# Delta-rule heads on one core: the inverse multiplied into keys and values of all chunks ahead of the walk, and two product groups per chunk in place of three

## The chip, the cores and the metric

The kernel runs on one core of one Trainium2 chip. The metric is the device time of one execution in microseconds, the median of several runs. Names of engines: PE multiplies matrices, DVE, ACT and POOL (GpSimd) work elementwise, SP issues transfers.

## What is computed

Two transformer blocks over 1024 tokens of width 1024, in fp32. The first mixes sliding-window attention with four gated delta-rule heads of width 128. The change touches only these heads. In each, over chunks of tokens (`C` of them), with `T` the inverse of a unit lower triangular matrix:

```
T = lax.linalg.triangular_solve(eye + L, eye, left_side=True, lower=True)
u = einsum('bhncs,bhnsd->bhncd', T, v_beta)
w = einsum('bhncs,bhnsd->bhncd', T, k_beta * jnp.exp(g)[..., None])
...
def step(state, inp):
    q_i, k_i, u_i, w_i, a_i, d_i = inp
    v_new = u_i - einsum('bhck,bhkv->bhcv', w_i, state)
    o = einsum('bhck,bhkv->bhcv', q_i, state) + einsum('bhcs,bhsv->bhcv', a_i, v_new)
    state = state * d_i[..., None, None] + einsum('bhck,bhcv->bhkv', k_i, v_new)
    return state, o
```

The reference uses chunks of 64 tokens, the kernel 8 chunks of 128 (`CH = 8`, `P = 128`), which gives the same result.

## The kernel before

Each engine has a program of its own, written out in order, and they meet at counting semaphores (`s["..."]`); `bump(h, per, k)` is the k-th count in head h. Nothing is reordered by a scheduler: the order of the rows of an engine is the order of the code.

Large weight products are done in split precision: activations and weights are each split in a high and a low part (`x_hi`, `x_lo`, `w_hi`, `w_lo`) and three passes are summed in `pairs`, each pass being two 128x512 matmuls per tile of 128 inputs. The function `fill` of a head runs such passes for the next head's projections (in the last head for the output projection), between the head's own small products, so that PE has work while DVE and ACT turn one small product into the operand of the next. In the walk `fill_scan(n)` issues n passes. A head gives 39 passes to its walk; the last head 22, of which most are two passes wide since its step is 7/4 of a tile (`output_part`), 38 in all.

A head (`dn_head(h)`, h = 0 to 3) runs so:

- convolution and SiLU of queries, keys, values; norms; decays. `A[0]`, `A[1]`: normalized queries and keys, features by tokens. `B[0]`: keys by tokens, scaled for the state update (DVE, semaphore `kd`). `B[2]`: the matrix to be inverted (DVE, eight operations at L2170), `B[3]`: the attention matrix.
- inversion by levels (small 32x32 and 64x64 products on PE, DVE between them): the result, transposed, is `TT = B[5]`. `scale(0)` and `scale(1)` on DVE make `A[5]` (queries) and `A[6]` (keys) times the decay. `A[7]`: values by tokens.
- the walk over the chunks (PE L1193 to L1211, DVE L2277 to L2297). Per chunk PE has three groups of products in fp32, with a wait for DVE ahead of each: keys times state (to `mid[:, 2]`) with queries times state; the inverse times the difference (to `mid[:, 3]`); the update product with the attention product. DVE between them subtracts (L2282, recorded at L1931), multiplies by beta (L2285) and updates the state (L2293). The `state` tile has four slices: 0 and 1 the state, 2 the difference, 3 the new values.
- beside the walk, `beside_scan(c, k)` gives DVE pieces of the next head: taps of its convolutions (L2063, L2068), evacuations of `pairs` (`dn_take`), gains.

ACT, as soon as tap 3 of the keys' convolution is done (`beside_scan(6, 0)`), runs `dn_in(h + 1)`: SiLU, then Square, then a load of the table set for logarithm and exponential (L1616), and then `dn_square(h)`, the square of the walk's output, whose sums PE takes after three more passes of fill (`dn_out_sums`, a product of `tmp` with ones). This order on ACT is the same for heads 0 to 2; the last head has no `dn_in` behind it.

Of the kernel before, what the change touches and what calls it, by code (L numbers as in the profile page):

```python
# [151 lines left out]
def build(nc, w_stream, w_up, w_down, x_t, p_t, params, pool_w, consts, att_masks, rope_cos, rope_sin, h_spill, h_ops,  # L152
          out_t):
    ctx = ExitStack()
    with ctx:
# [203 lines left out]

        OUT_ROWS = mid[:, 0:2, :].rearrange("p b (k t) -> p k b t", k=2)  # L360
        CHUNK_GAIN = stat[:, 72:72 + CH]
        LESS_SINK = stat[:, 88:88 + QH]

        ident = cst[:, C_IDENT:C_IDENT + P]
# [38 lines left out]
        def chunks(ap, n=CH):  # L403
            return ap.rearrange("p (c t) -> p c t", c=n)
# [100 lines left out]
        def bump(h, per, k):  # L505

            return h * per + k
# [205 lines left out]
        def _(pe):  # L713
            def mm(out, w, x, start, stop):
                return nc.tensor.matmul(out, w, x, start=start, stop=stop)  # L715
# [357 lines left out]
            def dn_head(h):  # L1073
# [20 lines left out]
                def fill_scan(n):  # L1094
                    for n in range(spent[0], spent[0] + n):
                        fill(18 + n // 3, passes=(n % 3,))
                    spent[0] = n + 1
# [21 lines left out]
                    ins = mm(mid23[:, c * P:(c + 1) * P], B[7][:, c * P:(c + 1) * P], tri, True, True)  # L1119
                ins.then_inc(s["g_psum"], 1)  # L1120
                fill(*{0: (3, 4), DN_H - 1: (3,)}.get(h, (2, 3)))
                pe.wait_ge(s["dn_exp"], bump(h, 4, 2))
                pe.wait_ge(s["dn_arg"], bump(h, 2, 2))
                pe.wait_ge(s["dn_act"], bump(h, 6, 6))
                if h:
# [10 lines left out]
                ins.then_inc(s["kq_psum"], 1)  # L1136
                fill(6)

                pe.wait_ge(s["kd"], bump(h, 1, 1))
                for c in range(CH):  # L1140
                    ins = mm(mid01[:, c * P:(c + 1) * P], A[1][:, c * P:(c + 1) * P], A[0][:, c * P:(c + 1) * P],
                             True, True)
# [37 lines left out]
                block_products(2, 2, 8 * SM, [(d - 1, block(Y_C, d), block(TT_C, d)) for d in (1, 3)], SM, s["p2_psum"])  # L1180
                fill_level(9)
                pe.wait_ge(s["t_new"], bump(h, 8, 8))
                pe.wait_ge(s["vt"], bump(h, 1, 1))
                block_products(0, 1, 0, [(2, chunks(B[2])[0:64, :, 64:P], chunks(T_64))], 64, s["y_psum"])
                fill_level(10)
                pe.wait_ge(s["y"], bump(h, 6, 6))
# [2 lines left out]
                fill_level(11)  # L1189

                pe.wait_ge(s["tt_upper"], bump(h, 7, 7))
                pe.wait_ge(s["scaled"], bump(h, 2, 2))
                for c in range(CH):  # L1193


                    cs = slice(c * P, (c + 1) * P)
                    if c:
                        pe.wait_ge(s["state_new"], bump(h, CH - 1, c))
                        mm(mid[:, 2, 0:P], A[6][:, cs], state[:, c % 2, :], True, True).then_inc(s["scan_psum"], 1)
                        mm(mid01[:, cs], state[:, c % 2, :], A[5][:, cs], True, False)  # L1200
                        fill_scan(1 if last else (0, 3, 1, 2, 1, 2, 1, 2)[c])
                        pe.wait_ge(s["scan_sb"], bump(h, 2 * CH - 1, 2 * c))
                    mm(mid[:, 3, 0:P], B[5][:, cs], state[:, 2, :] if c else A[7][:, cs], True, True)\
                        .then_inc(s["scan_psum"], 1)
                    fill_scan(1 if last else (1, 1, 3, 1, 2, 1, 2, 2)[c])
                    pe.wait_ge(s["scan_sb"], bump(h, 2 * CH - 1, 2 * c + 1))
                    if c < CH - 1:
                        mm(mid[:, 2, P:2 * P], B[0][:, cs], state[:, 3, :], True, True).then_inc(s["scan_psum"], 1)
                        fill_scan(1 if last else (2, 3, 1, 3, 1, 3, 1)[c])
                    ins = mm(mid01[:, cs], state[:, 3, :], B[3][:, cs], c == 0, True)  # L1210
                ins.then_inc(s["dn_o_psum"], 1)  # L1211
                assert spent[0] == (22 if last else 39), spent
                if last:
# [210 lines left out]
        def _(act):  # L1424
# [133 lines left out]
            def dn_head(h):  # L1558
# [22 lines left out]
                act.wait_ge(s["g_psum"], bump(h, 1, 1))  # L1581
                a(A[4], mid23, ACT.Exp, s["dn_exp"])
                a(CHUNK_GAIN, chunks(mid23)[:, :, P - 1], ACT.Exp, s["dn_exp"])
                act.wait_ge(s["dn_arg"], bump(h, 2, 1))
                a(stat[:, 8:16], stat[:, 8:16], ACT.Exp, s["dn_exp"])
                act.wait_ge(s["dn_arg"], bump(h, 2, 2))
# [20 lines left out]
                for d in (0, 2):  # L1607
                    rows = slice(SM * d, SM * (d + 1))
                    a(in_banks(TT, 2, P)[rows, :, :, SM * (d + 1):SM * (d + 2)], from_banks(2, 2, 8 * SM, SM, rows), ACT.Copy,
                      s["tt_upper"])  # L1610
                if last:
                    act.wait_ge(s["y_psum"], bump(h, 6, 6))
                    act.dma_start(DN_RES7, x_t[:, KT - 1, :]).then_inc(x_in[KT - 1], 16)
# [315 lines left out]
        def _(dve):  # L1929
# [198 lines left out]
            def dn_head(h):  # L2128
# [22 lines left out]
                    dn_take(h, 3)  # L2151
                    split_some(5, 6)
                g_col = small[:, 160 + h * CH:160 + (h + 1) * CH]
                dve.wait_ge(s["dn_exp"], bump(h, 4, 2))
                tt(stat[:, 8:16], chunks(mid23)[:, :, P - 1], g_col, ALU.subtract, s["dn_arg"])
                dve.wait_ge(s["g_set"], bump(h, 2, 2))
                tt(B[1], mid23, B[6], ALU.subtract, s["dn_arg"])
# [2 lines left out]
                    by_quarter = A[n].rearrange("p (q t) -> p q t", q=4)  # L2160
                    tt(by_quarter, by_quarter, mid[:, :, n * QUARTER:(n + 1) * QUARTER], ALU.mult, s["l2"])
                dve.wait_ge(s["kq_psum"], bump(h, 3, 1))
                dve.wait_ge(s["dn_exp"], bump(h, 4, 3))
                tt(chunks(B[0]), chunks(mid01), along(stat[:, 8:16], P), ALU.mult, s["kd"])

                dve.wait_ge(s["kq_psum"], bump(h, 3, 2))
                dve.wait_ge(s["dn_exp"], bump(h, 4, 4))
                lt, dec = chunks(B[2]), chunks(B[1])
                for c in range(CH):
                    nc.vector.scalar_tensor_tensor(lt[:, c, :], chunks(mid23)[:, c, :],  # L2170
# [9 lines left out]
                    nc.vector.memset(TT[:, :], 0.0).then_inc(s["tt_new"], 1)  # L2180
                    nc.vector.memset(T_64, 0.0).then_inc(s["tt_new"], 1)

                def scale(k):
                    dve.wait_ge(s["l2"], bump(h, 2, 2))
                    tt(A[5 + k], A[k], A[4], ALU.mult, s["scaled"])

                def beside_level(n, k):

                    if (n, k) == (1, 0):
                        conv(h, 2, raw, taps=(0,))  # L2190
                    elif (n, k) == (1, 1):
                        conv(h, 2, raw, taps=(1,))
                        partial(1)
                    elif (n, k) == (2, 0):
                        conv(h, 2, raw, taps=(2,))
                    elif (n, k) == (2, 1):
                        conv(h, 2, raw, taps=(3,))
                    elif (n, k) == (3, 0):
                        scale(0)
                    elif (n, k) == (3, 1):  # L2200
                        dve.wait_ge(s["scaled"], bump(h, 2, 1))
                        partial(2)
                        if not last:
                            dn_take(h + 1, 0)
                    elif (n, k) == (4, 0):
                        scale(1)

                def beside_scan(c, k):

                    if last:  # L2210
                        if (c, k) == (1, 0):
                            partial(3)
                        elif (c, k) == (4, 0):
                            partial(4)
                    elif (c, k) == (0, 1):
                        dn_gains(h + 1, 0)
                    elif (c, k) == (0, 2):
                        dve.wait_ge(s["scaled"], bump(h, 2, 2))
                        dn_take(h + 1, 1)
                    elif (c, k) == (1, 1):  # L2220
                        conv(h, 0, ahead=1, taps=(0,))
                    elif (c, k) == (2, 0):
                        conv(h, 0, ahead=1, taps=(1,))
                    elif (c, k) == (2, 2):
                        conv(h, 0, ahead=1, taps=(2,))
                    elif (c, k) == (3, 1):
                        conv(h, 0, ahead=1, taps=(3,))
                    elif (c, k) == (4, 0):
                        conv(h, 1, ahead=1, taps=(0,))
                    elif (c, k) == (4, 2):  # L2230
                        conv(h, 1, ahead=1, taps=(1,))
                    elif (c, k) == (5, 1):
                        conv(h, 1, ahead=1, taps=(2,))
                    elif (c, k) == (6, 0):
                        conv(h, 1, ahead=1, taps=(3,))
                    elif (c, k) == (6, 2):
                        dn_take(h + 1, 2)
                    elif (c, k) == (7, 0):
                        dn_gains(h + 1, 1)
# [19 lines left out]
                for d in range(2):  # L2259
# [14 lines left out]
                nc.vector.tensor_copy(chunks(TT)[0:64, :, 64:P], chunks(mid[0:64, 1, :]))\  # L2274
                    .then_inc(s["tt_upper"], 1)

                for c in range(CH):  # L2277
                    cs = slice(c * P, (c + 1) * P)
                    if c:
                        dve.wait_ge(s["vt"], bump(h, 1, 1))  # L2280
                        dve.wait_ge(s["scan_psum"], bump(h, 3 * CH - 2, 3 * c))
                        tt(state[:, 2, :], A[7][:, cs], mid[:, 2, 0:P], ALU.subtract, s["scan_sb"])  # L2282
                        beside_scan(c, 0)
                    dve.wait_ge(s["scan_psum"], bump(h, 3 * CH - 2, 3 * c + 1))
                    nc.vector.tensor_scalar(state[:, 3, :], mid[:, 3, 0:P], small[:, h * CH + c:h * CH + c + 1], None,  # L2285
                                            ALU.mult).then_inc(s["scan_sb"], 1)
                    beside_scan(c, 1)
                    if c == CH - 1:
                        break
                    dve.wait_ge(s["scan_psum"], bump(h, 3 * CH - 2, 3 * c + 2))  # L2290
                    if c:
                        dve.wait_ge(s["state_new"], bump(h, CH - 1, c))
                        nc.vector.scalar_tensor_tensor(state[:, (c + 1) % 2, :], state[:, c % 2, :], CHUNK_GAIN[:, c:c + 1],  # L2293
# [656 lines left out]
```

## Time and profile before

| | |
|---|---|
| median of 3 runs | 2400.64 us (2400.09 to 2401.79) |
| profiled execution, its own time | 2402.05 us |
| its span, first to last instruction | 2400.2 us |
| PE busy | 2352.2 us, 98% |
| DVE busy | 1752.4 us, 73% |
| ACT busy | 947.9 us, 39% |
| POOL busy | 1695.7 us, 71% |

PE is busy nearly all the time, and its granted clock is at the upper level (2.4 GHz) in nearly all of the span. What matters for a change of order is therefore how long PE's own row of instructions is, and where it stands still between two of them. As the busy time of matmuls is pipelined, it is read from the starts of consecutive instructions, not from the busy share. The rows for this come under the diff.

### The profile page before, as it was taken

The page shows a single profiled execution, that of the slowest core. Times are in us where ns is not written, and L with a number is a line of the kernel's source. Part 1 is how long each engine was busy: PE and PEld are TensorE (multiplying, and loading weights), DVE is VectorE, ACT ScalarE, POOL GpSimd, SP SyncE. Part 2 cuts the span into 40 slices and gives each one's busy share as a digit, 9 for nine tenths or more (in the row PEclk, how much of TensorE's full clock was granted, in tenths as well). Part 3 has the DMA queues.
Part 4 walks back from the last instruction along what each step waited for, and adds up shares of the span by engine and source line. Part 5 has one row for each costly group of instructions (what it writes and reads, how often), then busy time and mean ns, then how long its engine had stood idle before and what let it go on. Part 6 is the DMA issues. An engine that isn't in the chain of part 4 may idle for free.

```text
span 2400.2 us, 40284 instructions
## 1 busy us (share of the span) xinstructions
PE 2352.2 (98%) x15294; PEld 1881.8 (78%) x15294; DVE 1752.4 (73%) x2425; ACT 947.9 (39%) x1488; POOL 1695.7 (71%) x2442
## 2 busy tenths in 40 slices
PE   8999999999999999999999999999999999999997
PEld 5767777777888878888787788887878888888885
DVE  4675656639777787788756877778388777878877
ACT  3263223316333343444424344444163333344443
POOL 4623333556999888888677656666669988898885
PEclk9999999999999999999999999999999999999999
DMA  5200000211444465543022111112214444754442
GB/s 172 71 19 27 29 28 28 98 45 62 158 156 172 151 245 181 176 142 115 33 79 91 45 36 36 37 36 98 70 49 170 155 145 146 258 173 143 135 146 88
DMA packets 109719, 254.68 MB, mean 106 GB/s; under 512 B 9312, under 2 KB 9696, under 8 KB 107360
## 3 DMA queue, kind: packets, MB, share of 16 engines
q1 hardware_dynamic: 104112, 233.43, 28.4%
q10 hardware_dynamic: 5424, 18.75, 2.3%
q8 instruction: 122, 2.00, 0.4%
q14 instruction: 61, 0.50, 0.1%
HBM read 181.88 MB, written 67.63 MB: 104 GB/s over the span
## 4 chain that ended last, share of the span: by engine, by line
PE 81%; DVE 12%; POOL 3%; issue 2%; ACT 1%; DMA 0%; DVEq 0%; ACTq 0%; SPq 0%; POOLq 0%
PE pairs L715 51%; PE mid L715 29%; DVE res L1931 3%; POOL w_lo L697 2%; DVE work L1931 2%; DVE work_r L1931 1%; DVE x_lo L1935 1%; DVE work L2338 1%; DVE x_lo L1931 1%; DVE tmp L1931 1%; PE mid L835 0%; PE pairs L1016 0%; DVE x_lo L2584 0%; DVE res L2036 0%; DVE res L2845 0%
## 5 line engine op out<-in xcount | busy, mean ns | idle before, releaser
L715 PE MATMUL pairs<-x_hi,w_hi 128*128 128x512 f32 x1576 | 534.8, 403 | 10.8 <-DVE work L1931 3.8
L715 PE MATMUL pairs<-x_lo,w_hi 128*128 128x512 f32 x1576 | 521.0, 395 | 1.0 <-DVE x_lo L2584 0.9
L715 PE MATMUL pairs<-x_hi,w_lo 128*128 128x512 f32 x1576 | 472.8, 393 | 0.0
L697 POOL TENSOR_TENSOR w_lo<-w_raw,w_hi 128x128 fp32r<-128x128 f32 x600 | 387.5, 680 | 57.5 <-ACT w_hi L1428 57.5
L663 POOL TENSOR_TENSOR idle<-idle 128x1 f32<-128x1 f32 x77 | 21.4, 278 | 510.8 <-PE pairs L715 510.8
L697 POOL TENSOR_TENSOR w_lo<-work,w_hi 128x128 fp32r<-128x128 f32 x512 | 311.9, 643 | 70.2 <-ACT w_hi L1428 68.1
L715 PEld LDWEIGHTS pairs<-x_hi,w_hi 128*128 128x128 f32 x1576 | 282.0, 189 | 86.2 <-issue 21.4
L715 PEld LDWEIGHTS pairs<-x_hi,w_lo 128*128 128x128 f32 x1576 | 293.1, 188 | 62.8 <-issue 0.8
L715 PEld LDWEIGHTS pairs<-x_lo,w_hi 128*128 128x128 f32 x1576 | 291.7, 188 | 64.3 <-issue 2.8
L670 POOL TENSOR_TENSOR w_lo<-w_raw,w_hi 128x256 fp32r<-128x256 f32 x308 | 311.8, 1043 | 6.4
L666 POOL TENSOR_SCALAR w_hi<-w_raw 128x256 fp32r<-128x256 f32 x308 | 302.6, 1007 | 0.0
L715 PE MATMUL pairs<-work_r,w_hi 128*128 128x512 f32 x1040 | 258.0, 389 | 0.0
L715 PE MATMUL mid<-work_r,w_hi 128*128 128x512 f32 x992 | 246.4, 390 | 3.0 <-DVE work_r L1931 2.5
L715 PEld LDWEIGHTS pairs<-work_r,w_hi 128*128 128x128 f32 x1040 | 195.0, 188 | 41.7 <-issue 1.2
L715 PEld LDWEIGHTS mid<-work_r,w_hi 128*128 128x128 f32 x992 | 185.7, 188 | 43.9 <-DVE work_r L1931 4.5
L1931 DVE TENSOR_TENSOR work<-work 128x512 f32<-128x512 f32 (+4 forms) x190 | 175.5, 936 | 27.2 <-DMA work<-res 14.9
L1428 ACT ACTIVATE w_hi<-work 128x512 fp32r<-128x512 f32 x128 | 80.6, 631 | 238.6 <-DVE work L1931 95.4
L1428 ACT ACTIVATE w_hi<-w_raw 128x512 fp32r<-128x512 f32 (+1 forms) x152 | 96.3, 635 | 186.5 <-DVE w_raw L1931 73.4
L697 POOL TENSOR_TENSOR w_lo<-x_lo_raw,w_hi 128x128 fp32r<-128x128 f32 x256 | 149.8, 620 | 11.0 <-ACT w_hi L1428 10.8
L715 PE MATMUL mid<-x_hi,w_hi 128*128 128x512 f32 x376 | 146.3, 389 | 0.0
L715 PE MATMUL mid<-x_lo,w_hi 128*128 128x512 f32 x376 | 146.3, 389 | 0.0
L697 POOL TENSOR_TENSOR w_lo<-w_sum,w_hi 128x128 fp32r<-128x128 f32 x240 | 134.8, 591 | 14.3 <-ACT w_hi L1428 14.2
(225 smaller groups left out, 3928.6 us busy)
## 6 DMA issues: line engine op xcount, KB each, us to landing
h_ops<-work SPq DMA_DIRECT2D x224, 256.0 KB, 3.9
w_raw<-w_stream SPq DMA_DIRECT2D x80, 512.0 KB, 3.6
w_raw<-w_up SPq DMA_DIRECT2D x120, 256.0 KB, 3.2
out_sq<-h_ops SPq DMA_DIRECT2D x28, 1024.0 KB, 5.3
x_lo_raw<-h_ops SPq DMA_DIRECT2D x28, 1024.0 KB, 5.6
work<-w_down SPq DMA_DIRECT2D x16, 1024.0 KB, 4.9
out_sq<-w_down SPq DMA_DIRECT2D x8, 1024.0 KB, 5.6
x_lo_raw<-w_down SPq DMA_DIRECT2D x8, 1024.0 KB, 5.7
```

The costliest lines, as they stand in the source:

```text
L663: nc.gpsimd.tensor_tensor(idle[:, 0:1], idle[:, 1:2], idle[:, 1:2], ALU.add)
L666: ins = nc.gpsimd.tensor_scalar(w_hi[:, slot, part], w_raw[:, slot, part], 1.0, None, ALU.mult)
L670: ins = nc.gpsimd.tensor_tensor(w_lo[:, slot, part], w_raw[:, slot, part], w_hi[:, slot, part], ALU.subtract)
L697: ins = nc.gpsimd.tensor_tensor(low[:, part], raw[:, part], high[:, part], ALU.subtract)
L715: return nc.tensor.matmul(out, w, x, start=start, stop=stop)
L1428: return nc.scalar.activation(out, in_, func, **kw).then_inc(sem_out, 1)
L1931: return nc.vector.tensor_tensor(out, a, b, op).then_inc(sem_out, 1)
L1935: nc.vector.scalar_tensor_tensor(x_lo[:, j, :], res[:, j, :], par[:, gain + j:gain + j + 1], x_hi[:, j, :], ALU.mult, ALU.subtract).then_i ...
L2338: nc.vector.scalar_tensor_tensor(out, src, g, less, ALU.mult, ALU.subtract).then_inc(s["t_sum"], 1)
```

## The change

It does not touch what is computed, only in which order the factors are multiplied. `T (v - k S)` becomes `T v - (T k) S`, with both products by `T` done for all eight chunks ahead of the walk.

- DVE makes a second product beside `B[0]`: keys by tokens times `TOKEN_GAIN` (a new exponential of eight columns on ACT) to `A[6]`. `scale(1)` goes.
- PE, once the inverse is there, multiplies `A[6]` by `TT` (8 products to `mid01`) and `TT` by `A[7]` (8 products to `mid23`). Four passes of fill follow (three in the last head).
- ACT copies `mid01` negated to `A[6]`, DVE multiplies `mid23` by beta to `A[7]`.
- In the walk the product by the inverse is gone. DVE has one operation from the product with the state to the new values and one to the state. Passes of fill are dealt anew: 39 in all in heads 0 to 2, 22 in the last, as before.

```diff
@@ PE, dn_head @@
-                pe.wait_ge(s["kd"], bump(h, 1, 1))
+                pe.wait_ge(s["kd"], bump(h, 2, 2))
...
                 pe.wait_ge(s["tt_upper"], bump(h, 7, 7))
-                pe.wait_ge(s["scaled"], bump(h, 2, 2))
+                pe.wait_ge(s["scaled"], bump(h, 1, 1))
                 for c in range(CH):
-
-
+                    cs = slice(c * P, (c + 1) * P)
+                    ins = mm(mid01[:, cs], A[6][:, cs], B[5][:, cs], True, True)
+                ins.then_inc(s["scan_psum"], 1)
+                for c in range(CH):
+                    cs = slice(c * P, (c + 1) * P)
+                    ins = mm(mid23[:, cs], B[5][:, cs], A[7][:, cs], True, True)
+                ins.then_inc(s["scan_psum"], 1)
+                fill_scan(3 if last else 4)
+                pe.wait_ge(s["vt"], bump(h, 2, 2))
+                for c in range(CH):
                     cs = slice(c * P, (c + 1) * P)
                     if c:
                         pe.wait_ge(s["state_new"], bump(h, CH - 1, c))
-                        mm(mid[:, 2, 0:P], A[6][:, cs], state[:, c % 2, :], True, True).then_inc(s["scan_psum"], 1)
+                        mm(mid[:, 3, 0:P], A[6][:, cs], state[:, c % 2, :], True, True).then_inc(s["scan_psum"], 1)
                         mm(mid01[:, cs], state[:, c % 2, :], A[5][:, cs], True, False)
-                        fill_scan(1 if last else (0, 3, 1, 2, 1, 2, 1, 2)[c])
-                        pe.wait_ge(s["scan_sb"], bump(h, 2 * CH - 1, 2 * c))
-                    mm(mid[:, 3, 0:P], B[5][:, cs], state[:, 2, :] if c else A[7][:, cs], True, True)\
-                        .then_inc(s["scan_psum"], 1)
-                    fill_scan(1 if last else (1, 1, 3, 1, 2, 1, 2, 2)[c])
-                    pe.wait_ge(s["scan_sb"], bump(h, 2 * CH - 1, 2 * c + 1))
+                        fill_scan((0, 2, 1, 1, 2, 1, 1, 1)[c] if last else (0, 3, 3, 3, 3, 2, 2, 2)[c])
+                    pe.wait_ge(s["scan_sb"], bump(h, CH, c + 1))
+                    new = state[:, 3, :] if c else A[7][:, cs]
                     if c < CH - 1:
-                        mm(mid[:, 2, P:2 * P], B[0][:, cs], state[:, 3, :], True, True).then_inc(s["scan_psum"], 1)
-                        fill_scan(1 if last else (2, 3, 1, 3, 1, 3, 1)[c])
-                    ins = mm(mid01[:, cs], state[:, 3, :], B[3][:, cs], c == 0, True)
+                        mm(mid[:, 2, P:2 * P], B[0][:, cs], new, True, True).then_inc(s["scan_psum"], 1)
+                    ins = mm(mid01[:, cs], new, B[3][:, cs], c == 0, True)
+                    if c < CH - 1:
+                        fill_scan((1, 1, 2, 1, 1, 2, 2)[c] if last else (3, 2, 2, 2, 3, 3, 2)[c])
@@ ACT, dn_head @@
                 a(CHUNK_GAIN, chunks(mid23)[:, :, P - 1], ACT.Exp, s["dn_exp"])
+                a(TOKEN_GAIN, small[:, 160 + h * CH:160 + (h + 1) * CH], ACT.Exp, s["dn_exp"])
...
+                act.wait_ge(s["scan_psum"], bump(h, 2 * CH, 1))
+                a(A[6], mid01, ACT.Copy, s["vt"], scale=-1.0)
@@ DVE, dn_head @@
                 tt(chunks(B[0]), chunks(mid01), along(stat[:, 8:16], P), ALU.mult, s["kd"])
+                tt(chunks(A[6]), chunks(mid01), along(TOKEN_GAIN, P), ALU.mult, s["kd"])
...
-                    elif (n, k) == (4, 0):
-                        scale(1)
...
+                dve.wait_ge(s["scan_psum"], bump(h, 2 * CH, 2))
+                tt(chunks(A[7]), chunks(mid23), along(small[:, h * CH:(h + 1) * CH], P), ALU.mult, s["scan_sb"])
                 for c in range(CH):
                     cs = slice(c * P, (c + 1) * P)
                     if c:
-                        dve.wait_ge(s["vt"], bump(h, 1, 1))
-                        dve.wait_ge(s["scan_psum"], bump(h, 3 * CH - 2, 3 * c))
-                        tt(state[:, 2, :], A[7][:, cs], mid[:, 2, 0:P], ALU.subtract, s["scan_sb"])
+                        dve.wait_ge(s["scan_psum"], bump(h, 2 * CH, 2 * c + 2))
+                        nc.vector.scalar_tensor_tensor(state[:, 3, :], mid[:, 3, 0:P], small[:, h * CH + c:h * CH + c + 1],
+                                                       A[7][:, cs], ALU.mult, ALU.add).then_inc(s["scan_sb"], 1)
                         beside_scan(c, 0)
-                    dve.wait_ge(s["scan_psum"], bump(h, 3 * CH - 2, 3 * c + 1))
-                    nc.vector.tensor_scalar(state[:, 3, :], mid[:, 3, 0:P], small[:, h * CH + c:h * CH + c + 1], None,
-                                            ALU.mult).then_inc(s["scan_sb"], 1)
                     beside_scan(c, 1)
```

What this does to PE's row shows at the end of a walk. These are PE's instructions for chunks 6 and 7 of head 0 before, from the product with the state of chunk 6 on (in a name like `mid<-state,res` the streamed operand stands first and the one held as weights second; `mid<-state,work` is the inverse's or the update's product):

```order
L715 MATMUL mid<-state,res 128x128
L715 MATMUL mid<-res,state 128x128
L715 MATMUL pairs<-x_lo,w_hi 128x512 x2
L715 MATMUL mid<-state,work 128x128
L715 MATMUL pairs<-x_hi,w_lo 128x512 x2
L715 MATMUL pairs<-x_hi,w_hi 128x512 x2
L715 MATMUL mid<-state,work 128x128
L715 MATMUL pairs<-x_lo,w_hi 128x512 x2
L715 MATMUL mid<-work,state 128x128
L715 MATMUL mid<-state,res 128x128
L715 MATMUL mid<-res,state 128x128
```

And the same stretch of the changed kernel, from the product with the state of chunk 6 to that of chunk 7:

```order
L716 MATMUL mid<-state,res 128x128
L716 MATMUL mid<-res,state 128x128
L716 MATMUL pairs<-x_hi,w_lo 128x512 x2
L716 MATMUL pairs<-x_hi,w_hi 128x512 x2
L716 MATMUL mid<-state,work 128x128
L716 MATMUL mid<-work,state 128x128
L716 MATMUL pairs<-x_lo,w_hi 128x512 x2
L716 MATMUL pairs<-x_hi,w_lo 128x512 x2
L716 MATMUL mid<-state,res 128x128
L716 MATMUL mid<-res,state 128x128
```

Two isolated products and a group of three became two pairs, each followed by two passes of fill.

On DVE, the same part of head 0 before, from the subtraction of chunk 5 to the beta product of chunk 7 (L2068 are taps of the next head's keys, `state<-res,mid` is the subtraction):

```order
L1931 TENSOR_TENSOR state<-res,mid 128x128
L2285 TENSOR_SCALAR state<-mid,small 128x128
L2068 SCALAR_TENSOR_TENSOR work<-res,par,work 128x1022
L2293 SCALAR_TENSOR_TENSOR state<-state,stat,mid 128x128
L1931 TENSOR_TENSOR state<-res,mid 128x128
L2068 SCALAR_TENSOR_TENSOR work<-res,par,work 128x1021
L2285 TENSOR_SCALAR state<-mid,small 128x128
L2293 SCALAR_TENSOR_TENSOR state<-state,stat,mid 128x128
L1931 TENSOR_TENSOR res<-pairs,r_tok 128x1024
L1931 TENSOR_TENSOR state<-res,mid 128x128
L1931 TENSOR_TENSOR work<-small,cst 128x1024
L2285 TENSOR_SCALAR state<-mid,small 128x128
```

And of the changed kernel, from the new values of chunk 5 (L2291) to the operation behind those of chunk 7 (L2300 updates the state):

```order
L2291 SCALAR_TENSOR_TENSOR state<-mid,small,res 128x128
L2078 SCALAR_TENSOR_TENSOR work<-res,par,work 128x1022
L2300 SCALAR_TENSOR_TENSOR state<-state,stat,mid 128x128
L2291 SCALAR_TENSOR_TENSOR state<-mid,small,res 128x128
L2078 SCALAR_TENSOR_TENSOR work<-res,par,work 128x1021
L2300 SCALAR_TENSOR_TENSOR state<-state,stat,mid 128x128
L1941 TENSOR_TENSOR res<-pairs,r_tok 128x1024
L2291 SCALAR_TENSOR_TENSOR state<-mid,small,res 128x128
L1941 TENSOR_TENSOR work<-small,cst 128x1024
```

The last tap of the keys (128x1021) now follows the new values of chunk 6, where before it followed the subtraction of chunk 6.

## Rows read from the trace of the kernel before

**Rows 1.** The page, part 4: share of the last chain by engine.

```profile
PE 81%; DVE 12%; POOL 3%; issue 2%; ACT 1%; DMA 0%; DVEq 0%; ACTq 0%; SPq 0%; POOLq 0%
```

**Rows 2.** Timeline (start us, duration us, engine, line): ends of the walks, heads 0 and 3.

```profile
235.18 0.38 PE L715 MATMUL mid<-res,work 128*128 128x128 f32 x2
263.08 0.71 PE L715 MATMUL pairs<-x_hi,w_hi 128*128 128x512 f32 x2
...
488.44 0.38 PE L715 MATMUL mid<-res,work 128*128 128x128 f32 x2
514.81 1.17 PE L715 MATMUL pairs<-x_lo,w_hi 128*128 128x512 f32 x4
```

**Rows 3.** Stretches, tile `pairs` alone: length, PE busy (instructions), other engines; heads 0, 3.

```profile
235.35:263.07 27.72, 23.37 (x78) 13.01 (x79) 2.43 (x2) 0.00 (x0) 1.00 0.13 38
488.60:514.79 26.19, 22.74 (x76) 12.64 (x77) 2.43 (x2) 0.00 (x0) 1.00 0.13 41
```

**Rows 4.** Timeline, PE: fill without a break; eight products in a row.

```profile
520.25 0.62 PE L715 MATMUL pairs<-x_hi,w_hi 128*128 128x512 f32 x2
520.70 0.62 PE L715 MATMUL pairs<-x_lo,w_hi 128*128 128x512 f32 x2
...
280.06 1.95 PE L715 MATMUL mid<-res 128*128 128x128 f32 x16
281.77 0.71 PE L715 MATMUL pairs<-x_hi,w_hi 128*128 128x512 f32 x2
```

**Rows 5.** Timeline, head 3, chunks 0 and 1: groups with two passes between.

```profile
489.59 0.38 PE L715 MATMUL mid<-state,work 128*128 128x128 f32 x2
...
490.74 0.38 PE L715 MATMUL mid<-work,state 128*128 128x128 f32 x2
490.96 0.39 PE L715 MATMUL mid<-state,res 128*128 128x128 f32 x2
...
491.45 0.29 DVE L1931 TENSOR_TENSOR state<-res,mid 128x128 f32<-128x128 f32 x1 [1.15 <-PE mid L715]
...
492.34 0.39 PE L715 MATMUL mid<-state,work 128*128 128x128 f32 x2
```

**Rows 6.** Tile `state`, DVE's update (ns min/median/max, first and last start).

```profile
L2293 DVE SCALAR_TENSOR_TENSOR state<-state,stat,mid x24: 333/346/349, 240.7 to 512.1; 128x128 f32<-128x128 f32 x24
```

**Rows 7.** Tile `state`: its engine sat idle before it (us, times) until.

```profile
  DVE state L2285: 8.3, 20
...
  DVE state L1931: 3.3, 17
```

**Rows 8.** Timeline, DVE and PE around the keys' transposes, head 1.

```profile
280.26 1.23 DVE L1931 TENSOR_TENSOR work<-mid,stat 128x1024 f32<-128x1024 f32 x1 [1.45 <-PE mid L835]
...
283.23 1.95 PE L715 MATMUL mid<-res 128*128 128x128 f32 x16
```

**Rows 9.** Timeline, end of head 0's walk: DVE's last tap, ACT, PE.

```profile
257.59 1.28 DVE L2068 SCALAR_TENSOR_TENSOR work<-res,par,work 128x1021 f32<-128x1021 f32 x1
...
261.07 1.28 ACT L1616 ACT_TABLE_LOAD   x1
...
262.84 0.49 PE L715 MATMUL mid<-work,state 128*128 128x128 f32 x2
...
263.37 1.03 ACT L1428 ACTIVATE tmp<-mid 128x1024 f32<-128x1024 f32 x1 [1.01 <-PE mid L715]
...
264.65 0.64 PE L715 MATMUL mid<-tmp,cst 128*32 128x256 f32 x8
```

**Rows 10.** Timeline, ACT: another table load and the operation behind it.

```profile
285.99 1.28 ACT L1428 ACT_TABLE_LOAD   x1
...
287.29 1.06 ACT L1428 ACTIVATE res<-res 128x1024 f32<-128x1024 f32 x1
```

**Rows 11.** Timeline, head 0, chunk 1: PE waiting for DVE's beta product.

```profile
239.74 0.35 DVE L2285 TENSOR_SCALAR state<-mid,small 128x128 f32<-128x128 f32 x1 [1.48 <-PE mid L715]
...
240.15 0.49 PE L715 MATMUL mid<-state,work 128*128 128x128 f32 x2
```

More of the change, by code:

```diff
@@ L361, in build @@
         CHUNK_GAIN = stat[:, 72:72 + CH]
+        TOKEN_GAIN = stat[:, 16:16 + CH]
         LESS_SINK = stat[:, 88:88 + QH]
@@ L1121, in dn_head @@
                 fill(*{0: (3, 4), DN_H - 1: (3,)}.get(h, (2, 3)))
-                pe.wait_ge(s["dn_exp"], bump(h, 4, 2))
+                pe.wait_ge(s["dn_exp"], bump(h, 5, 2))
                 pe.wait_ge(s["dn_arg"], bump(h, 2, 2))
@@ L1182, in dn_head @@
                 pe.wait_ge(s["t_new"], bump(h, 8, 8))
-                pe.wait_ge(s["vt"], bump(h, 1, 1))
+                pe.wait_ge(s["vt"], bump(h, 2, 1))
                 block_products(0, 1, 0, [(2, chunks(B[2])[0:64, :, 64:P], chunks(T_64))], 64, s["y_psum"])
@@ L2153, in dn_head @@
                 g_col = small[:, 160 + h * CH:160 + (h + 1) * CH]
-                dve.wait_ge(s["dn_exp"], bump(h, 4, 2))
+                dve.wait_ge(s["dn_exp"], bump(h, 5, 2))
                 tt(stat[:, 8:16], chunks(mid23)[:, :, P - 1], g_col, ALU.subtract, s["dn_arg"])
@@ L2162, in dn_head @@
                 dve.wait_ge(s["kq_psum"], bump(h, 3, 1))
-                dve.wait_ge(s["dn_exp"], bump(h, 4, 3))
+                dve.wait_ge(s["dn_exp"], bump(h, 5, 4))
                 tt(chunks(B[0]), chunks(mid01), along(stat[:, 8:16], P), ALU.mult, s["kd"])
+                tt(chunks(A[6]), chunks(mid01), along(TOKEN_GAIN, P), ALU.mult, s["kd"])
                 dve.wait_ge(s["kq_psum"], bump(h, 3, 2))
-                dve.wait_ge(s["dn_exp"], bump(h, 4, 4))
+                dve.wait_ge(s["dn_exp"], bump(h, 5, 5))
                 lt, dec = chunks(B[2]), chunks(B[1])
@@ L2181, in dn_head, with scale @@
                     nc.vector.memset(T_64, 0.0).then_inc(s["tt_new"], 1)
-                def scale(k):
+                def scale():
                     dve.wait_ge(s["l2"], bump(h, 2, 2))
-                    tt(A[5 + k], A[k], A[4], ALU.mult, s["scaled"])
+                    tt(A[5], A[0], A[4], ALU.mult, s["scaled"])
                 def beside_level(n, k):
@@ L2198, in beside_level @@
                     elif (n, k) == (3, 0):
-                        scale(0)
+                        scale()
                     elif (n, k) == (3, 1):
-                        dve.wait_ge(s["scaled"], bump(h, 2, 1))
+                        dve.wait_ge(s["scaled"], bump(h, 1, 1))
                         partial(2)
@@ L2217, in beside_scan @@
                     elif (c, k) == (0, 2):
-                        dve.wait_ge(s["scaled"], bump(h, 2, 2))
                         dn_take(h + 1, 1)
@@ L2289, in dn_head @@
                         break
-                    dve.wait_ge(s["scan_psum"], bump(h, 3 * CH - 2, 3 * c + 2))
+                    dve.wait_ge(s["scan_psum"], bump(h, 2 * CH, 2 * c + 3))
                     if c:
```

## The prediction

> **What bounds the kernel now.** I read the page first: PE carries 81% of the chain that ended last [rows 1], so a change counts by what it adds to PE's own row of instructions and by the gaps it opens or closes in it. The reader is to look at starts, not at busy time. A walk with the fill behind it runs from 235.18 to 263.08 in head 0, 27.90 us, and from 488.44 to 514.81 in head 3, 26.37 us [rows 2]; heads 1 and 2 repeat head 0 within 0.03 us. Then I asked how much of that PE must take. The stretches hold 78 matmuls of fill in head 0 and 76 in head 3 [rows 3], so 39 and 38 passes. A pass without a break takes 0.455 us (two starts are 0.45 apart), eight products in a row take 1.71 us, 0.214 each [rows 4]. A product between fills costs a little more, since PE changes over twice: from 488.44 to 489.59 there are one product and two passes, 1.15 - 0.91 = 0.24 us for the product; the group of three is 492.34 - 490.74 = 1.60, less two passes 0.69 us [rows 2, 5].
>
> So PE's small products before cost 7 groups of three and 16 lone ones (8 by the inverse, 7 updates, the last attention product): 4.83 + 3.84 = 8.67 us a head. With 39 passes (17.75) that makes 26.42; the walk took 27.90. **PE stands still or starts late for 1.48 us in each of heads 0 to 2**, and for 26.37 - 8.67 - 17.29 = 0.41 us in head 3: 4.85 us in all. The view of the tile `state` agrees on the place: 20 weight loads sat idle for the beta product (L2285), 8.3 us together, and 17 for the subtraction (L1931), 3.3 us [rows 7]. At one of the first kind the product starts 0.06 us after DVE ends [rows 11]. Loads normally run ahead of matmuls, so of those 11.6 us only the part beyond this lead is PE's loss.
>
> **The change, part by part.**
>
> *Products.* 16 are added in one row (3.42 us, with one change-over of 0.03: 3.45), and the 8 by the inverse go. What is left are 29 products in 14 pairs and one alone. A pair does not occur before; it lies between two lone products without change-over (0.43) and two with it (0.48), and I take 0.47, the lone product and 0.23 for the next as in the group of three. So 14 x 0.47 + 0.24 = 6.82, together 10.27 us against 8.67: **+1.60 us a head, +6.4 us** in four.
>
> *The waits in the walk.* The beta product falls away as an operation of its own, and every wait gets more cover. From the product with the state to DVE's operation on it pass 0.49 us (490.96 to 491.45) [rows 5]; the new operation has the form of the state update, 0.35 us [rows 6]; PE starts 0.06 us later [rows 11]. That is 0.90 us, while PE has the pair and two or three passes: 1.38 or 1.84. The same holds for the update. The exception is DVE itself: a tap of the convolution (1.28 us [rows 9]) now stands between new values and state update in chunks 2, 3, 5 and 6, and behind the state update in 2 and 4. A tap plus operation plus start is 1.28 + 0.35 + 0.06 = 1.69 us, more than the 1.38 of a pair and two passes, less than the 1.84 of three. I followed the order chunk by chunk: where only two passes stand, the wait before was passed with time to spare (about 0.9 us in chunk 2, 0.6 in chunk 3, 0.3 in chunk 6), so no wait should be reached early. In the last head a pair and one single pass (0.92) stand against 0.90, which is level. I take all of the lost time as won: **-4.85 us**. It is the most that can be won here; the other bound is nothing.
>
> *Ahead of the walk.* ACT's copy of `mid01` (1.03 us for this size, as the Square in rows 9) runs under the second eight products (1.71) and four passes (1.82). DVE's product over `mid23` (1.23, as in rows 8) starts behind the eighth product and has the four passes. Both are hidden; uncovered, the second would cost 1.2 us a head. The key product that DVE now makes early follows one that ends at 281.49 and ends itself by 282.72; PE needs it at 283.23 [rows 8]: 0.5 us to spare. Queued behind it are the eight operations of L2170, 2.2 us in all, which then end by 284.9, just before PE's eight products that start at 283.23 and take 1.71; nothing waits for them sooner. `scale(1)` goes from a place where DVE waited for PE anyway: nothing. The exponential of eight columns lies in ACT's idle time.
>
> *What is late next.* Here I expect the new wait. ACT has SiLU, Square and the table load between the last tap of the keys and the square of the walk's output. Before, the tap ended at 258.87, the table load at 262.35, and the walk's last product started at 262.84, so ACT was still waiting for PE until 263.37; PE took the sums at 264.65, 0.1 us behind its fill [rows 9]. In the changed order the tap follows the new values of chunk 6. Counted from that chunk's product with the state: tap from 0.49 + 0.27 to 2.04; PE needs three pairs and six passes, 3 x (0.47 + 0.91) = 4.14, to its last product. The tap then ends 2.10 us ahead of the last product, where it was 3.97. ACT needs 3.49 us from the end of the tap to a free table (258.87 to 262.36), and Square would have started 0.53 behind the last product, so it comes 3.49 - 2.63 = 0.86 us late. PE's three passes of fill were used up already, so PE waits all of it, in heads 0 to 2 (head 3 has no `dn_in` behind it): **+2.6 us**. If the square were covered by anything, the term would be nothing; if the tap ran 0.3 us longer beside POOL, 3.5.
>
> The table load is in this term with its 1.28 us, and the row of another one shows the next operation 0.02 us behind it (285.99 + 1.28 = 287.27, start 287.29) [rows 10]. The Trainium skill speaks against the change here: its page "ScalarE: Activation LUTs", section "What ACT_TABLE_LOAD costs", adds a drain of 1.38 us to the load, 2.66 us for each switch. By the page the square would be 1.38 us later still in three heads, and the time 4.1 us above the one by the row, 2408.9; the row decides, and no such drain shows in it.
>
> **The sum.** +6.4 - 4.85 + 2.6 = +4.15 us. On the profiled execution's own time of 2402.05 us (span 2400.2 and 1.85 around it) that is 2406.2; this execution lay 1.4 us over the median of 2400.64, on which I predict **2404.8 us**, 0.17% slower. What a measurement of this kernel can tell from no change is about 0.2%, 4.8 us, so the forecast lies just inside.
>
> **The rivals.**
>
> - *The square is not late* (0.20). It needs the tap earlier than I counted or slack in PE's wait. For it: the square was ready in time before with 1.01 us to spare on ACT. Then +1.55: 2402.2.
> - *DVE becomes the wait in the walk* (0.17). Up to five waits a head (state update in chunks 2, 3, 6, new values in 5 and 7) have two passes against a tap or an evacuation, 0.3 us short each if no slack is carried over: 1.35 us in three heads, +4.0 on top: 2408.8. Against it: the slack carried over, above.
> - *ACT is held on behind the table load* (0.05). Where the load at L1616 ends, ACT waited for PE anyway, so a hold would not show before. If it is as long as the load again, 1.28 us, three squares give 3.8: 2408.6. Against it: none behind the load of rows 10. The drain on the page named above is such a hold.
> - *The waits were dearer than the starts say* (0.05), the rival on the other side. If the idle time of weight loads is all lost to PE, 11.6 us come back [rows 7]: 6.4 - 11.6 = -5.2, and with the square in time 2395.4. It decides from 11.2 us won on, 6.4 and the 4.8 of the bound. Against it: products and passes priced from undisturbed rows leave only 4.85.
> - Something else, either way (0.03).
>
> **How the numbers follow.** My forecast has 0.50, with 2403.3 to 2407.0 of its own (square late by 0.5 to 1.2 us, won time 3.5 to 4.85, pairs at 0.45 to 0.48). Some 0.29 of it lies within 4.8 us, 0.21 above. Same: 0.29 + 0.20 + 0.01 = 0.50; slower: 0.21 + 0.17 + 0.05 + 0.01 = 0.44; faster: 0.05 + 0.01 = 0.06. The range takes in the square in time at the low end, with products 0.7 us cheaper, and the wait for DVE at the high end, 0.7 dearer: 2401.5 to 2409.5. It leaves out the fourth rival, part of the third and the rest.
>
> **What would show it.** The product step is right if the stretch from the first of the 16 products to the fill behind the walk is about 28.0 us in heads 0 to 2 and 27.6 in head 3, with 32 more products than before. The won waits are right if no weight load waits for DVE in the walk beyond a tenth; the new line is then the sole DVE operation ahead of the pairs. The late square shows on ACT: the table load is followed by Square at once, without idle time, and PE waits near 1 us at the first `mid<-tmp,cst` of heads 1 to 3. I am wrong if Square still waits for PE there, if DVE's updates come right behind a tap with PE idle, or if ACT's copy or DVE's product ahead of the walk appears as what PE waited for.

## The result and the profile after

The changed kernel takes 2405.71 us, the median of 13 runs (2403.23 to 2410.45), against 2400.84 us (2398.37 to 2403.18, 13 runs) for the kernel before: ratio 1.002, 95% interval 1.0013 to 1.0027. That is +4.9 us, slower by a hair over the 0.2% that the prediction took for the least a measurement can tell; the interval lies wholly above 1. The forecast was +4.15.

The page of the changed kernel, its span, the busy time and the last chain, for [rows 1]:

```profile
span 2404.7 us, 40365 instructions
PE 2353.5 (98%) x15358; PEld 1891.0 (79%) x15358; DVE 1747.2 (73%) x2397; ACT 952.4 (40%) x1496; POOL 1699.3 (71%) x2442
...
PE 80%; DVE 12%; POOL 4%; ACT 2%; issue 2%; DMA 1%; SPq 0%; DVEq 0%; ACTq 0%; POOLq 0%
```

PE has 64 matmul instructions more: 32 products of two instructions each, as priced. DVE has 28 fewer. The busy share of PE is the same 98% and tells nothing; the starts do. The walk of head 0, from the first of the sixteen products to the fill behind the last product, and that of head 3, in the timeline of the changed kernel (start, duration; for [rows 2]):

```profile
237.49 1.95 PE L716 MATMUL mid<-work,res 128*128 128x128 f32 x16
239.27 1.95 PE L716 MATMUL mid<-res,work 128*128 128x128 f32 x16
...
265.35 0.71 PE L716 MATMUL pairs<-x_hi,w_hi 128*128 128x512 f32 x2
...
492.05 1.95 PE L716 MATMUL mid<-work,res 128*128 128x128 f32 x16
...
519.53 1.16 PE L716 MATMUL pairs<-x_lo,w_hi 128*128 128x512 f32 x4
```

Head 0 takes 265.35 - 237.49 = 27.86 us, heads 1 and 2 take 27.90 each by the same two starts, head 3 takes 519.53 - 492.05 = 27.48. Before it was 27.90, 27.93, 27.90 and 26.37. The walks of heads 0 to 2 cost what they cost before, though they hold eight products more. The next rows are the view of the tile `state` in the changed kernel: time that an engine sat idle until DVE was done, and how often, for [rows 7]:

```profile
  DVE state L2291: 0.4, 2
...
  DVE state L2300: 0.2, 1
```

11.6 us over 37 times have become 0.6 us over three, all in head 3, 0.2 us each. DVE keeps up even where a tap is slow: in chunk 5 of heads 0 to 2 the tap took 1.82 us for the usual 1.27, POOL making low parts of weights beside it (whether POOL was the cause is not tested). The update behind it came late, and PE's product with the new state started a pair and three passes on, at 261.10, without a wait:

```profile
258.60 1.82 DVE L2078 SCALAR_TENSOR_TENSOR work<-res,par,work 128x1022 f32<-128x1022 f32 x1
...
260.34 0.34 DVE L2300 SCALAR_TENSOR_TENSOR state<-state,stat,mid 128x128 f32<-128x128 f32 x1
...
261.10 0.38 PE L716 MATMUL mid<-state,res 128*128 128x128 f32 x2
```

The end of head 0's walk, timeline of DVE, ACT and PE, for [rows 9]:

```profile
261.79 1.27 DVE L2078 SCALAR_TENSOR_TENSOR work<-res,par,work 128x1021 f32<-128x1021 f32 x1
...
265.20 0.39 PE L716 MATMUL mid<-work,state 128*128 128x128 f32 x2
265.27 1.28 ACT L1626 ACT_TABLE_LOAD   x1
...
266.56 1.02 ACT L1435 ACTIVATE tmp<-mid 128x1024 f32<-128x1024 f32 x1
...
267.64 0.64 PE L716 MATMUL mid<-tmp,cst 128*32 128x256 f32 x8 [0.68 <-ACT tmp L1435]
```

The tap ends at 263.06, 2.14 us ahead of the last product (3.97 before), ACT's table load starts after that product, and Square follows the load 0.01 us behind its end, with no wait for PE. It starts 1.36 us behind the last product, where it was 0.53. PE's sums start 2.44 us behind the last product, where it was 1.81 (264.65 - 262.84 in [rows 9]), and a new wait appears. The waits of PE from 190 to 530 us, before and then after (total, times, longest):

```profile
PE mid L715 <- issue: 1.8, 3, 1.0
PE pairs L715 <- issue: 1.0, 2, 0.6
```

```profile
PE mid L716 <- issue: 2.2, 3, 1.2
PE mid L716 <- ACT tmp L1435: 2.0, 3, 0.7
```

Three times 0.68 us for ACT's square, once behind each of heads 0 to 2. "Issue" is time in which PE waited for nothing that the profile shows; it falls on the runs of 32x32 products, or on a pass of fill beside them, in every kernel here and adds 0.2 to 1.6 us at a time. From the head-0 sums of squares (188.84 before, 190.69 after) to those behind head 3 (516.82 and 521.52) the two traces take 327.98 and 330.83 us: +2.85. Without the "issue" time of either (2.8 and 2.2) it is +3.4. I take these 3.4 us as what the change does to the trace.

### The profile page after: what moved, and what is told of

Its sections match the earlier page's. It is cut to its first block, busy times and chain, and to the rows that moved or that the text cites. A ratio compares the mean times of both kernels' runs of the same rounds, so it can differ in the third digit from the quotient of the medians.

```text
span 2404.7 us, 40365 instructions
## 1 busy us (share of the span) xinstructions
PE 2353.5 (98%) x15358; PEld 1891.0 (79%) x15358; DVE 1747.2 (73%) x2397; ACT 952.4 (40%) x1496; POOL 1699.3 (71%) x2442
## 4 chain that ended last, share of the span: by engine, by line
PE 80%; DVE 12%; POOL 4%; ACT 2%; issue 2%; DMA 1%; SPq 0%; DVEq 0%; ACTq 0%; POOLq 0%
PE pairs L716 51%; PE mid L716 28%; DVE res L1941 2%; POOL w_lo L698 2%; DVE work L1941 2%; DVE work_r L1941 2%; DVE x_lo L1945 1%; DVE work L2345 1%; POOL w_hi L667 1%; DVE x_lo L1941 1%; DVE tmp L1941 1%; POOL w_lo L671 1%; DMA x_lo_raw<-h_ops 1%; PE mid L836 0%; ACT work L1435 0%
## 5 line engine op out<-in xcount | busy, mean ns | idle before, releaser
L667 POOL TENSOR_SCALAR w_hi<-w_raw 128x256 fp32r<-128x256 f32 x308 | 310.1, 1031 | 0.0
```

The source lines that it names most:

```text
L667: ins = nc.gpsimd.tensor_scalar(w_hi[:, slot, part], w_raw[:, slot, part], 1.0, None, ALU.mult)
```

## The experiments

All are timed against the kernel before on the same chip. Several differ by less than such a timing tells; so for each the trace is read at the same places: the length of the walk, the distance from the walk's last product to the sums of squares behind it, and PE's waits.

**The last tap one place earlier** (`e1_tap_early`), on the changed kernel:

```diff
-                    elif (c, k) == (6, 0):
+                    elif (c, k) == (5, 2):
                         conv(h, 1, ahead=1, taps=(3,))
```

> The changed kernel, with the keys' last tap one place earlier on DVE (behind the state update of chunk 5, not behind the new values of chunk 6). Theory (the late square costs PE 0.83 us in each of three heads): ACT starts SiLU about 1.2 us earlier, Square waits for PE again, the stall at the first product with tmp goes in heads 1 to 3: 2.0 to 2.5 us less than the changed kernel, so about +2.4 us against the kernel before. Rival (the square is not what PE waits for, or the tap now holds the new values of chunk 6 back): no gain, or a new PE wait for DVE in chunk 6 of up to 0.3 us a head.

Measured: 2404.59 us, 11 runs, ratio to before 1.0014 (1.0005 to 1.0023). The timeline at the end of head 0's walk:

```profile
262.44 1.28 ACT L1626 ACT_TABLE_LOAD   x1
...
263.40 0.39 PE L716 MATMUL mid<-work,state 128*128 128x128 f32 x2
...
263.82 1.03 ACT L1435 ACTIVATE tmp<-mid 128x1024 f32<-128x1024 f32 x1
...
265.08 0.64 PE L716 MATMUL mid<-tmp,cst 128*32 128x256 f32 x8
```

Square starts 0.42 us behind the last product and PE's sums 1.68 us, for 1.36 and 2.44; the wait for ACT is gone from PE's list in all heads, and the walks stay at 27.90 to 27.95, so the new values of chunk 6 were not held back. From first to last sums the heads take 330.42 us, but with 3.5 us of "issue"; without, 326.9 for 328.6 of the changed kernel. That is 1.7 us, a little under the 2.0 to 2.5 expected; at the place itself, from the fill behind the walk to the sums, it is 0.7 us a head, 2.2 in three. The median moved by 1.1 us, the right way, to +3.8 on the kernel before where +2.4 was expected; the interval (+1.2 to +5.5) leaves both open.

**The table load behind the square** (`e2_table_later`), on the changed kernel:

```diff
                     dn_square(h - 1)
+                    nc.scalar.preload_act_table_set("natural_log_exp_and_others")
...
                     dn_in(h + 1)
-                    nc.scalar.preload_act_table_set("natural_log_exp_and_others")
```

> The changed kernel, with ACT's table load for heads 0 to 2 behind the square of the walk's output, not ahead of it. Theory: the square starts 0.53 us behind the walk's last product again, PE's stall goes (2.0 to 2.5 us less than the changed kernel), and the load is hidden under PE's sums of squares, ACT's logarithm starting some 0.3 to 0.4 us later relative to the square with over 1 us to spare at PE. Rival (ACT is held on behind a table load, by more than its 1.28 us): the logarithm and the exponential come over 2 us later, and PE waits for them instead, so that little or nothing is won.

Measured: 2404.59 us, 11 runs, ratio 1.0014 (1.0005 to 1.0023). ACT's timeline behind head 0's walk:

```profile
264.47 1.03 ACT L1435 ACTIVATE tmp<-mid 128x1024 f32<-128x1024 f32 x1 [0.37 <-PE mid L716]
265.51 1.28 ACT L1573 ACT_TABLE_LOAD   x1
266.80 0.47 ACT L1435 ACTIVATE tmp<-mid,cst 128x256 f32<-128x256 f32 x1
```

Square waits for PE again and starts in time; the logarithm starts 0.01 us behind the load and nobody waits for it. The sums come 1.69 us behind the last product in all three heads, no wait for ACT is left, and the heads take 329.38 us, 326.8 without the "issue" time: 1.8 us less than the changed kernel, where 2.0 to 2.5 were expected. The median moved by 1.1 us again. Two different ways to free ACT by the walk's end remove the same wait, so it was the chain of DVE's tap and ACT's SiLU, Square and load, as read. No hold behind the load beyond its own 1.28 us shows in either place.

**The key products twice** (`e3_products_twice`), on the changed kernel:

```diff
-                for c in range(CH):
+                for c in [*range(CH), *range(CH)]:
                     cs = slice(c * P, (c + 1) * P)
                     ins = mm(mid01[:, cs], A[6][:, cs], B[5][:, cs], True, True)
```

> The changed kernel, with the eight products of keys by the inverse made twice in every head (same operands, same place). It prices eight products in a row in this place. Theory (PE's row of instructions is the bound): 1.71 us a head, 6.8 us in four, more than the changed kernel, so +11.7 us against the kernel before. Rival (PE has slack ahead of the walk and products are partly hidden): clearly less than 6.8.

Measured: 2409.39 us, 6 runs, ratio 1.0034 (1.0022 to 1.0046). PE's timeline:

```profile
235.15 3.73 PE L716 MATMUL mid<-work,res 128*128 128x128 f32 x32
238.72 1.50 PE L716 MATMUL mid<-res,work 128*128 128x128 f32 x12
```

Sixteen products take 3.57 us for 1.78 with eight. The walks take 29.66, 29.68, 29.64 and 29.24 us, 1.74 to 1.80 more than the changed kernel's in every head, 7.1 in all: PE's row of instructions is the bound there and nothing hides a product. From first to last sums it is +6.3. By the medians it was only +3.7 us, which taken alone would fit the rival that products are partly hidden; the walks, longer by the full price in all four heads, speak against it. The interval of this kernel, +5.3 to +11.0 us on before, holds what the trace shows (3.4 + 7.1 = 10.5), but not the +11.7 that was expected. Outside the heads this trace is 3.6 us shorter than the changed kernel's; 2.1 of that lie ahead of them, where the changed kernel's clock fell once (last section).

**The kernel before with its fill dealt anew** (`e4_before_redealt`):

```diff
-                    fill_scan(1 if last else (1, 1, 3, 1, 2, 1, 2, 2)[c])
+                    fill_scan(1 if last else (2, 2, 3, 2, 2, 2, 2, 2)[c])
...
-                        fill_scan(1 if last else (2, 3, 1, 3, 1, 3, 1)[c])
+                        fill_scan(1 if last else (1, 2, 1, 2, 1, 2, 1)[c])
```

> The kernel before, only with the 39 passes of fill of heads 0 to 2 dealt anew: two or more behind every product by the inverse (2,2,3,2,2,2,2,2 for 1,1,3,1,2,1,2,2), paid by those behind the update product (1,2,1,2,1,2,1 for 2,3,1,3,1,3,1). Theory (what the change won in the walk is PE's wait for the beta product where only one pass covers it): five or so waits of 0.2 to 0.25 us go in each of three heads, the walk takes 26.8 to 27.0 us for 27.9, in all 3.0 us less than the kernel before. Rival (three groups a chunk cost this time however the fill is dealt): the walk stays at 27.9 us, waits only move to other places.

Measured: 2397.88 us, 11 runs, ratio 0.9986 (0.9977 to 0.9995). Start and end of head 0's walk:

```profile
235.27 0.38 PE L715 MATMUL mid<-res,work 128*128 128x128 f32 x2
...
262.23 0.70 PE L715 MATMUL pairs<-x_hi,w_hi 128*128 128x512 f32 x2
```

The tile `state`, time idle until DVE was done, and one such place that is left (chunk 6, the weight load of the update product):

```profile
  DVE state L2285: 3.5, 9
  DVE state L1931: 3.3, 17
```

```profile
258.33 0.30 PEld L715 LDWEIGHTS mid<-state,work 128*128 128x128 f32 x2 [0.47 <-DVE state L2285]
```

20 waits for the beta product became 9. The walks of heads 0 to 2 take 26.96, 26.94 and 26.95 us, 0.95 less each, head 3 the same 26.37. Two thirds of what the change wins in these walks can be had without it, with three groups a chunk and eight products fewer. It was four waits a head, not five or so: the products behind a single pass of fill (chunks 0, 1, 3, 5) lost 0.24 us each, as PE started them 0.37 us behind the instruction before, where an undisturbed one starts 0.23 behind, and their second instruction 0.21 behind the first for 0.11. The waits in chunks 6 and 7, behind two passes, were left. The 17 at the subtraction stayed too, 0.2 us each at the weight load. PE's products there start on time (0.23), only their second instruction comes 0.02 to 0.03 us late: that part of [rows 7], 3.3 us, was almost none of it PE's loss.

**Less cover ahead of the walk** (`e5_cover_short`), on the changed kernel:

```diff
-                fill_scan(3 if last else 4)
+                fill_scan(3 if last else 2)
...
-                        fill_scan((1, 1, 2, 1, 1, 2, 2)[c] if last else (3, 2, 2, 2, 3, 3, 2)[c])
+                        fill_scan((1, 1, 2, 1, 1, 2, 2)[c] if last else (4, 2, 2, 2, 3, 3, 3)[c])
```

> The changed kernel with two passes of fill ahead of the walk in heads 0 to 2 in place of four; the other two lie behind the update products of chunks 0 and 6. It takes away the cover of ACT's copy and DVE's product over all chunks. Theory (DVE's product ends 3.2 us behind the start of the second eight products, four passes reach to 3.5): two passes reach to 2.6, PE waits 0.6 us for DVE at the first product of the walk in each of three heads, the walk takes 28.5 us for 27.9. The pass added in chunk 6 also puts the walk's last product 0.45 us later behind the keys' last tap, so that the square's stall shrinks by about as much; in sum between 0 and +1 us against the changed kernel. Rival (the cover was not needed, DVE starts its product earlier than behind the eighth product): no wait there, and the walk stays at 27.9.

Measured: 2406.64 us, 10 runs, ratio 1.0021 (1.0012 to 1.003). The timeline ahead of the walk of head 0:

```profile
239.82 1.22 DVE L1941 TENSOR_TENSOR res<-mid,small 128x1024 f32<-128x1024 f32 x1 [4.01 <-PE mid L716]
...
241.19 0.46 PE L716 MATMUL mid<-res,work 128*128 128x128 f32 x2 [0.48 <-DVE res L1941]
```

The walks of heads 0 to 2 take 28.60 us, 0.7 more, PE waits 0.48 us for DVE's product three times, and the wait for the square shrinks from 0.68 to 0.23. The median is 0.9 us above the changed kernel's, within the 0 to +1 expected. The four passes are what hides the new work ahead of the walk.

**One more pass moved in the kernel before** (`e6_redealt_more`), against the edit above:

```diff
-                        fill_scan(1 if last else (0, 3, 1, 2, 1, 2, 1, 2)[c])
+                        fill_scan(1 if last else (0, 2, 1, 2, 1, 2, 1, 2)[c])
...
-                    fill_scan(1 if last else (2, 2, 3, 2, 2, 2, 2, 2)[c])
+                    fill_scan(1 if last else (2, 2, 3, 2, 2, 2, 3, 2)[c])
```

> The kernel before with the fill dealt anew as in the last experiment on it, and one more pass moved, from behind the state products of chunk 1 to behind the inverse's product of chunk 6, where a tap of the convolution stands between DVE's two operations. Theory: PE's remaining wait at chunk 6 (0.47 us at the weight load) goes, 0.2 us a head, and nothing new waits in chunk 1; the walk takes 26.7 for 26.95 us, the whole 0.6 us less, 3.5 us under the kernel before. Rival (the take of a pair on DVE ahead of the subtraction of chunk 1 then comes late): the wait moves there and the walk stays at 26.95.

Measured: 2397.68 us, 11 runs, ratio 0.9983 (0.9974 to 0.9992) to a kernel before at 2401.05 beside it. The tile `state` again:

```profile
  DVE state L2285: 2.3, 7
```

The walks take 26.65 to 26.66 us, 0.3 less again, and no wait came up in chunk 1. Against the 26.42 that products and passes must take, 0.24 us are left, most of it at the last product of the walk (chunk 7), where the weight load still waits 0.37 us for the beta product. This and the one before it are the fastest kernels here, 0.14% and 0.17% under the kernel before and 0.3% under the changed one; they can't be told from each other by time.

## Why the prediction held, step by step

- **Products, forecast +6.4.** Right in kind: 64 instructions more, and each product in a row costs PE its full length, shown by doubling eight. The price of a pair was a little high. By the walks of heads 0 to 2, which took 27.86 to 27.90 us without a wait, 17.75 is fill, so that 45 products cost 10.14 us, not 10.27: +1.47 a head, +5.9.
- **The waits in the walk, forecast -4.85.** Right: together with the products the four walks were forecast at +1.55 and came to -0.04 - 0.03 + 0 + 1.11 = +1.04, which less the +5.9 leaves -4.9 for the waits. The idle time at DVE's operations fell from 11.6 to 0.6 us. That most of it was the dealing of the fill, four waits a head with one pass of cover, and not the third group as such, was not in the forecast; it is shown by winning 2.9 us of it, and with one more pass moved 3.8, in the kernel before.
- **Ahead of the walk, forecast nothing.** Right, and shown to be owed to the cover: with two passes less PE waits 0.48 us a head. The key product that DVE makes early started at 284.43 in head 1, took 1.21 us, and PE's next eight products started at 286.25: 0.6 us to spare, 0.5 forecast.
- **The late square, forecast +2.6.** Right in place, in the heads it hits, and in cause: heads 0 to 2, Square 0.83 us later behind the last product (forecast 0.86). Too high in what PE loses. The walks above end at the fill behind the last product, so what is to be added to them is counted from there: the sums came 267.64 - 265.35 = 2.29 us behind it for 264.65 - 263.08 = 1.57, 0.72 a head and 2.2 in all. I had counted the delay of ACT in full, but before, PE's sums started 0.25 us behind Square's end (264.65, against 263.37 + 1.03), as its own fill kept it busy; now it is 0.06 (267.64 against 266.56 + 1.02). Those 0.2 us were slack. The 0.1 us that the prediction reads as PE being behind its fill were no wait for Square: in `e1_tap_early`, too, where Square is early, the sums start 0.1 us after a third pass of 0.455. Two experiments took the loss away.
- **The table load.** The load takes 1.28 us and the next operation starts 0.01 us behind it, where it now bounds PE. The Trainium skill's page "ScalarE: Activation LUTs" adds a drain of 1.38 us in "What ACT_TABLE_LOAD costs"; in none of these traces does ACT show one, and in each of them 18 or more of the 34 loads are followed within 0.02 us. The rival built on a hold falls.
- **DVE as the wait in the walk** and **waits dearer than the starts say** fall by the same trace; the latter also by the 17 waits at the subtraction, which stayed in the kernel before with its fill dealt anew, at almost no cost. (The former was priced a little low in the prediction: five times 0.3 us in three heads is 4.5 us, not 4.0.)

The terms as measured make 1.04 + 2.2 = 3.2 us (head 3's sums came as soon behind its walk as before), the heads in the trace 2.85 raw and 3.4 without "issue". The medians say 4.9, with 3.1 to 6.5 as the interval. Whether the 1.5 us between are chance or a cost outside the heads is open. Behind the heads the two traces take 1883.4 and 1883.1 us, but the 1883.4 of the kernel before hold a fall of the clock worth 1.6 us (last section), so without it the changed kernel's stretch is 1.3 us longer. The other traces without a fall there take 1881.7 us (`e4_before_redealt`), and 1881.6, 1882.8 and 1882.9 (`e3_products_twice`, `e5_cover_short`, `e1_tap_early`): kernels of one kind differ among themselves by as much. That the forecast of 4.15 lies so near to the median of 4.9 is in part luck: its products and its square were 0.9 us too high together, and that stands against this unexplained rest.

## What to carry to other kernels

An engine that is never idle by the page can still lose time at waits of a few tenths; it is found by pricing its instructions from undisturbed rows and comparing the sum with the stretch, and cured most cheaply by dealing the covering work to the waits that have too little, before operations are added to take a wait away. Shortening a dependent chain helps only by the time that the bound engine really loses to it, and each added instruction on that engine is paid in full. When a stage is reordered, look at what was queued behind its last piece on the other engines: here a tap moved by two microseconds, and a table load nobody had waited for became the thing PE waits for.

## What the runs showed that was not expected

PE's granted clock fell to its lower level (1.2 GHz) for a short stretch, in some executions and not in others, and at different places. Stretches of the kernel before, of the changed one, and of `e1_tap_early` (length, busy times, then granted clock, DMA share, GB/s):

```profile
1376.00:1382.00 6.00, 4.85 (x56) 4.01 (x57) 3.19 (x6) 2.59 (x6) 0.81 (x1) 0.72 0.29 87
```

```profile
24.00:30.00 6.00, 5.50 (x32) 3.79 (x36) 0.00 (x0) 0.00 (x0) 0.45 (x1) 0.72 0.26 87
```

```profile
24.00:30.00 6.00, 6.00 (x50) 4.08 (x51) 0.00 (x0) 0.00 (x0) 0.00 (x0) 1.00 0.29 87
```

In the changed kernel's trace the clock fell early, behind a wait of PE for the low part of a weight, and passes start 0.85 us apart for 0.455:

```profile
24.50 0.73 PE L716 MATMUL pairs<-x_hi,w_hi 128*128 128x512 f32 x2 [2.19 <-POOL w_lo L671]
...
26.42 1.05 PE L716 MATMUL pairs<-x_hi,w_hi 128*128 128x512 f32 x2
27.27 1.05 PE L716 MATMUL pairs<-x_lo,w_hi 128*128 128x512 f32 x2
```

In the kernel before's trace it fell at 1378 us, behind another wait of PE, of 1.92 us. The same wait, 1.90 to 1.94 us long, stands at that place of the program in all eight traces; the clock fell behind it in three (before, `e2_table_later`, `e6_redealt_more`) and not in the other five. Four passes at that pace cost about 1.6 us. So two traces of these kernels can differ by most of what the late square costs, without a difference in the program, and the comparison had to be made stretch by stretch. The "issue" time on PE at the 32x32 products, 2 to 3.5 us an execution and now in one level of the inversion and now in another, is a second such source.
